# Unscaled rows in the gather table, and later sums in the last expert, of a one-core decoder step

**Profile.** How to read it: one execution, slowest core, us unless ns; L and a number is a source line. 1 busy time by engine, 2 the same in 40 slices (tenths; PEclk the granted TensorE clock), 3 DMA queues, 4 the chain that set the end, 5 groups by cost and what they waited for, 6 DMA issues and landing times.

```text
span 1452.3 us, 23996 instructions
## 1 busy us (share of the span) xinstructions
PE 1386.8 (95%) x8228; PEld 1266.7 (87%) x8228; DVE 1087.2 (75%) x1592; ACT 829.0 (57%) x1224; POOL 147.1 (10%) x175
## 2 busy tenths in 40 slices
PE   6999999899999999999999998995999999999986
PEld 6988899899999999999888998983888888888874
DVE  5678776967666664466786779665999998999877
ACT  4355557734433333343554586254888888888764
POOL 2000002401000000001000025022011011001000
PEclk9999999999999999999999999996999999999999
DMA  6443234444544444445333444485999999999992
GB/s 226 131 136 101 88 120 148 120 145 143 177 142 146 137 143 141 144 144 162 105 88 102 125 137 136 136 320 169 375 369 370 407 380 371 398 388 371 384 367 70
DMA packets 83591, 299.85 MB, mean 206 GB/s; under 512 B 9568, under 2 KB 10848, under 8 KB 83504
## 3 DMA queue, kind: packets, MB, share of 16 engines
q1 hardware_dynamic: 78192, 279.96, 56.1%
q0 software_dynamic: 5312, 18.72, 4.3%
HBM read 287.07 MB, written 11.58 MB: 206 GB/s over the span
## 4 chain that ended last, share of the span: by engine, by line
PE 56%; issue 26%; DVE 11%; POOL 3%; ACT 2%; DMA 2%; POOLq 0%; SPq 0%; DVEq 0%; ACTq 0%
PE ps L1369 17%; PE ps L1371 16%; PE ps L1370 16%; DVE wlo L871 3%; ACT whi L525 1%; DVE hs L1084 1%; DMA ysum<-ysum_d 1%; PE ps L1468 1%; POOL ysum_d L506 1%; POOL spare L478 1%; PE ps L1484 1%; DVE mwlo L936 1%; PE ps L1444 1%; PE ps L1493 1%; DVE ig L1071 1%
## 5 line engine op out<-in xcount | busy, mean ns | idle before, releaser
L871 DVE TENSOR_TENSOR wlo<-raw,whi 128x1024 fp32r<-128x1024 f32 x232 | 288.5, 1244 | 185.5 <-ACT whi L525 184.8
L525 ACT ACTIVATE whi<-raw 128x1024 fp32r<-128x1024 f32 x216 | 228.5, 1058 | 336.0 <-PE ps L1371 333.1
L936 DVE TENSOR_TENSOR mwlo<-mraw,mwhi 128x1024 fp32r<-128x1024 f32 x293 | 350.2, 1224 | 44.5 <-ACT mwhi L525 39.3
L525 ACT ACTIVATE mwhi<-mraw 128x1024 fp32r<-128x1024 f32 x293 | 307.4, 1060 | 74.8 <-PE ps L1657 72.4
L1369 PE MATMUL ps<-xuh,whi 128*128 128x336 f32 x576 | 185.5, 322 | 11.7 <-DVE xul L883 8.1
L1370 PE MATMUL ps<-xul,whi 128*128 128x336 f32 x576 | 183.3, 318 | 0.0
L1371 PE MATMUL ps<-xuh,wlo 128*128 128x336 f32 x576 | 183.1, 318 | 0.0
L1369 PE MATMUL ps<-xnh,whi 128*128 128x336 f32 x544 | 176.7, 325 | 4.8 <-DVE wlo L871 4.0
L1371 PE MATMUL ps<-xnh,wlo 128*128 128x336 f32 x544 | 172.5, 317 | 0.0
L1370 PE MATMUL ps<-xnl,whi 128*128 128x336 f32 x544 | 172.0, 316 | 0.0
L1655 PE MATMUL ps<-mwhi,xeh 128*128 128x512 f32 x384 | 153.8, 400 | 0.6 <-DVE xel L1298 0.6
(11 more groups left out here) (302 smaller groups left out, 2649.0 us busy)
## 6 DMA issues: line engine op xcount, KB each, us to landing
mraw<-w_moe SPq DMA_DIRECT2D x295, 512.0 KB, 7.8
raw<-w_mix SPq DMA_DIRECT2D x160, 512.0 KB, 3.6
raw<-w_ffn SPq DMA_DIRECT2D x72, 512.0 KB, 3.6
x<-x_in SPq DMA_DIRECT2D x4, 336.0 KB, 5.7
tok_d<-xt POOLq DMA_DIRECT2D x3, 448.0 KB, 5.0
ysum_d<-zero POOLq DMA_DIRECT2D x3, 448.0 KB, 6.1
ysum<-ysum_d POOLq DMA_DIRECT2D x3, 448.0 KB, 10.9
o_y<-nt SPq DMA_DIRECT2D x8, 168.0 KB, 1.9
```

The source lines that it names most:

```text
L525: return nc.scalar.activation(out, in_, ACT.Copy)
L871: v.tensor_tensor(wlo[c % SPLIT][:, :, :], raw[:, c % RING, :].rearrange("p (k n) -> p k n", n=P), f32(whi[c % SPLIT][:, :, :]), ALU.subtr ...
L936: v.tensor_tensor(mwlo[q % MRING][:, :, :], mraw[:, q % MRING, :].rearrange("p (k n) -> p k n", n=512), f32(mwhi[q % MSPLIT][:, :, :]), AL ...
```

**Timings so far.**

| what | value |
|---|---|
| time, median of 3 runs | 1454.37 us (1453.67 to 1454.45) |
| profiled execution: time, span | 1454.13 us, 1452.3 us |
| PE busy | 1386.8 us (95%) |
| DVE, ACT, POOL busy | 1087.2, 829.0, 147.1 us |
| mean granted TensorE clock | 0.986 |
| DMA over the span | 299.85 MB, 206 GB/s |

**Computes.**

```python
def rmsnorm(x, g):
    y = x * lax.rsqrt(jnp.mean(x * x, axis=-1, keepdims=True) + RMS_EPS)
    return y * g

def swiglu(h, w_gate, w_up, w_down):           # 1024 -> 1536 -> 1024 in an expert
    return (jax.nn.silu(h @ w_gate) * (h @ w_up)) @ w_down

def moe_ffn(h, w_router, b_router, w_gate, w_up, w_down):   # h = rmsnorm(x, ln_ffn)
    logits = h @ w_router + b_router
    top_v, top_i = lax.top_k(logits, 2)
    top_w = jax.nn.softmax(top_v, axis=-1)
    combine = jnp.sum(jax.nn.one_hot(top_i, 8) * top_w[..., None], axis=-2)
    out = 0
    for e in range(8):
        out = out + combine[..., e:e + 1] * swiglu(h, w_gate[e], w_up[e], w_down[e])
    return out                                  # x + out, then rmsnorm(x, ln_final)
```

**Change tried.**

- The table holds unscaled rows. Each row is written in two halves; the first half (features 0 to 511) as soon as it is turned, during the last projection, the second after it. GpSimd no longer scales.
- Top-k works on logits times the row's root. The reciprocal roots travel, split in two parts, with the combine weights through the small matmul that finds an expert's rows, and ScalarE and VectorE apply them per slot at the SiLU and at the product with the up projection.
- TensorE runs 12 filler matmuls before the mask and 12 more before the first gather's rows. The first product of an expert waits for the high rows only; its third pass waits for the low rows.
- In the eighth expert the sums of the other seven are turned after chunk 27 instead of after chunk 15, and added to `x` at eight successive chunks. The last down projection is computed one half of the outputs at a time. The last three splits of the ring, and the wait for all additions, are moved behind the final additions.
- The ring has 24 chunks, six of them loaded later. One `ys` buffer instead of two. The `ysum_d` table is zeroed after the second gather.

```diff
-MRING, MSPLIT, LEAD = 18, 8, 7
-N_OWN, N_PREF = 2, 6
+MRING, MSPLIT, LEAD = 24, 8, 7
+N_OWN, N_EARLY = 2, 18
+NR = 6
+N_WARM = 12
...
             for j in range(MRING):
-                sy.dma_start(mraw[:, j, :], w_moe[j]).then_inc(mraw_loaded[j], 16)
+                if j == N_EARLY:
+                    sy.wait_ge(pe_chunk, BASE[1] + N_MIX)
+                if j == N_EARLY + 1:
+                    sy.wait_ge(logits_mm, 1)
+                if j == N_EARLY + 2:
+                    sy.wait_ge(tok_written, 16 * (2 * NT + 1))
+                sy.dma_start(mraw[j][:, :], w_moe[j]).then_inc(mraw_loaded[j], 16)
...
-            pool.wait_ge(rt_ready, 1)
-            for t in range(NT):
-                pool.wait_ge(tok_a, t + 1)
-                pool.tensor_scalar(xt[0:TR, t, 0:512], xt[0:TR, t, 0:512], rt3[0:TR, t:t + 1], None, ALU.mult).then_inc(tok_scaled, 1)
-            for t in range(NT):
-                pool.wait_ge(tok_scaled, t + 1)
-                pool.wait_ge(tok_b, t + 1)
-                pool.dma_start(tok_d[TR * t:TR * t + TR, :], xt[0:TR, t, :]).then_inc(tok_written, 16)
+            for half, copied in ((0, tok_a), (1, tok_b)):
+                for t in range(NT):
+                    pool.wait_ge(copied, t + 1)
+                    pool.dma_start(tok_d[TR * t:TR * t + TR, 512 * half:512 * half + 512], xt[0:TR, t, 512 * half:512 * half + 512])\
+                        .then_inc(tok_written, 16)
...
+            act.wait_ge(tok_mm, KD)
+            for t in range(NT):
+                copy(xt[0:TR, t, 512:D], ps[TOK_BANK[NT + t]][0:TR, :]).then_inc(tok_b, 1)
             act.wait_ge(logits_mm, 1)
...
-                        nc.scalar.activation(esg[:, :], ps[0][:, :], ACT.Silu).then_inc(m_silu, 1)
+                        nc.scalar.activation(esg[:, :], ps[0][:, :], ACT.Silu, scale=scales[:, 2 * e + 1:2 * e + 2]).then_inc(m_silu, 1)
...
                 for h in range(2):
-                    dst = yeh if e == NE - 1 else ys[e % 2]
+                    if last and h == 0:
+                        act.wait_ge(y_half, r + 1)
+                    else:
+                        act.wait_ge(mpe_chunk, r * N_MOE + (e * N_EXP + N_EXP))
+                    dst = yeh if last else ys
                     nc.scalar.activation(dst[:, 512 * h:512 * h + 512], ps[2 + h][:, :], ACT.Copy,
-                                         scale=cws[:, e:e + 1]).then_inc(ye_hi if e == NE - 1 else ye_done, 1)
+                                         scale=scales[:, 2 * e:2 * e + 1]).then_inc(ye_hi if last else ye_done, 1)
+                if last:
+                    for j in range(N_EXP - 3, N_EXP):
+                        mhi(e * N_EXP + j + LEAD, r)
...
-                    if e == NE - 1 and 17 <= j <= 31 and j % 2:
-                        m = (j - 17) // 2
+                    if last and 26 <= j <= 33:
+                        m = j - 26
                         ve.wait_ge(ysum_mm, r * KD + (m + 1))
                         v.tensor_tensor(x[:, m, :], ps[5 + m % 3][:, 0:T], x[:, m, :], ALU.add).then_inc(m_add, 1)
...
+            def keep_clock():
+                for n in range(N_WARM):
+                    mm(ps[1][:, :], onesr[:, :], mwhi[0][:, n % 2, :], start=True, stop=True)
+            pe.wait_ge(x_added, 3 * KD)
+            keep_clock()
             pe.wait_ge(mask_ready, 1)
...
             slot_rows(0).then_inc(idx_mm, 1)
+            keep_clock()
...
+                def down_by_halves(j0):
+                    b = (3 * e + 2) % 2
+                    pe.wait_ge(ht_lo, r * (3 * NE) + (3 * e + 3))
+                    for h in range(2):
+                        for d in range(4):
+                            pe.wait_ge(mlo_done, r * N_MOE + (c0 + j0 + d + 1))
+                            ins = passes(j0 + d, hth[b][:, d, :], htl[b][:, d, :], ps[2 + h][:, :], h, False, d == 3)
+                            if h:
+                                ins.then_inc(mpe_chunk, 1)
+                            elif d == 3:
+                                ins.then_inc(y_half, 1)
...
-                if last:
-                    pe.wait_ge(st_evac, r + 1)
-                    sums(0)
-                    sums(1)
                 down(16, 0, range(4))
...
+                up(24, 2)
                 if last:
-                    sums(4)
-                    sums(5)
-                up(24, 2)
-                if not last:
+                    sums(0)
+                    sums(1)
+                    sums(2)
+                else:
                     turn_rows(e + 1, 1, r)
                 down(28, 1, range(2))
                 turn_hidden(2)
                 if last:
+                    sums(3)
+                    sums(4)
+                down(28, 1, range(2, 4))
+                if last:
+                    sums(5)
                     sums(6)
                     sums(7)
-                down(28, 1, range(2, 4))
-                down(32, 2, range(3))
-                if last:
                     pe.wait_ge(sel_built, r * NE + (NE + 1))
                     pe.wait_ge(m_add, r * (2 * KD) + KD)
                     slot_rows(0).then_inc(idx_mm, 1)
-                down(32, 2, range(3, 4))
-                if last:
-                    pe.wait_ge(ye_lo, r * 2 + 2)
+                    down_by_halves(32)
                     for m in range(KD):
+                        if m % 4 == 0:
+                            pe.wait_ge(ye_lo, r * 2 + (m // 4 + 1))
...
-                    pe.wait_ge(m_add, r * (2 * KD) + 2 * KD)
+                else:
+                    down(32, 2, range(4))
```

More of the change, by code:

```diff
@@ L169, in build_step @@
         ut = at("ut", [P, T], F32, XC_ + 6720)
-        mraw = at("mraw", [P, MRING, CH], F32, 54272)
-        mwlo = [at(f"mwlo{i}", [P, 2, 512], F32R, 54272 + 4096 * i) for i in range(MRING)]
+        mraw_at = [54272 + 4096 * i + (32768 if i >= N_EARLY else 0) for i in range(MRING)]
+        mraw = [at(f"mraw{i}", [P, CH], F32, a) for i, a in enumerate(mraw_at)]
+        mwlo = [at(f"mwlo{i}", [P, 2, 512], F32R, a) for i, a in enumerate(mraw_at)]
         mwhi = [at(f"mwhi{i}", [P, 2, 512], F32R, 128000 + 4096 * i) for i in range(MSPLIT)]
@@ L180, in build_step @@
         htl = [at(f"htl{i}", [P, 4, SLOTS], F32R, 41472 + 4096 * i) for i in range(2)]
[L181 to L184, removed]
+        ys = at("ys", [P, D], F32, 47616)
+        yeh = at("yeh", [P, D], F32R, 47616)
+        yel = at("yel", [P, D], F32R, 14848)
         selt = at("selt", [P, T], F32R, 51712)
@@ L204, in build_step @@
         stout = at("stout", [P, STATE_OUT], F32, o); o += STATE_OUT * 4
-        qt = at("qt", [P, (TP - 256 + TS) * 8], F32, o); o += 2560
+        qt = at("qt", [P, (TP - 256 + TS) * 8], F32, o)
+        sel = at("sel", [P, NT, SLOTS], F32R, o)
+        spare = at("spare", [P, 32], F32, o + 1536); o += 2560
         def small(name, n, dt=F32):
@@ L491, in _ @@
             with pool.Fori(0, n_rounds) as r:
[L492 to L495, removed]
                 for e in range(NE):
                     gather(e + 1, r)
+                    if e == 0:
+                        for t in range(NT):
+                            pool.dma_start(ysum_d[TR * t:TR * t + TR, :].rearrange("p (a f) -> p a f", f=P),
+                                           zeros[0:TR]).then_inc(zero_done, 16)
+                        pool.dma_start(ysum_d[DUMP:DUMP + SLOTS, :].rearrange("p (a f) -> p a f", f=P), zeros).then_inc(zero_done, 16)
                     if e < NE - 1:
@@ L784, in _ @@
                                  bias=eps[0:TR, :], scale=1.0 / D).then_inc(rms3_done, 1)
[L785 to L791, removed]
             act.wait_ge(top_gap, 1)
             nc.scalar.activation(e2[0:TR, :], dlt[0:TR, :], ACT.Exp).then_inc(top_exp, 1)
+            mhi(6)
             act.wait_ge(rounds_ready, 1)
@@ L808, in expert @@
                     high_rows(0, 1, r)
+                last = e == NE - 1
                 for j in range(N_EXP):
-                    mhi(e * N_EXP + j + LEAD, r)
+                    if not (last and j >= N_EXP - 3):
+                        mhi(e * N_EXP + j + LEAD, r)
                     if j in (3, 11, 23):
@@ L815, in expert @@
                             act.wait_ge(m_h, r * (3 * NE) + n)
-                        nc.scalar.activation(esg[:, :], ps[0][:, :], ACT.Silu).then_inc(m_silu, 1)
+                        if e == 0:
+                            act.wait_ge(cw_ready, r + 2)
+                        else:
+                            act.wait_ge(idx_ready, r * NE + (e + 1))
+                        nc.scalar.activation(esg[:, :], ps[0][:, :], ACT.Silu, scale=scales[:, 2 * e + 1:2 * e + 2]).then_inc(m_silu, 1)
                     if j in (12, 24, 30):
@@ L820, in expert @@
                         copy(hth[n % 2][:, :, :], ps[4][:, :].rearrange("p (k n) -> p k n", k=4)).then_inc(ht_hi, 1)
-                    if e < NE - 1 and j in (20, 28):
+                    if not last and j in (20, 28):
```

(115 more changed lines are left out.)

42 lines of the change are left out of this document (21 added, 21 removed).

**Outcome.** Faster: a run takes 0.51% less time than it did.

| | before | changed |
|---|---|---|
| time, median (5 runs each) | 1454.28 us (1453.61 to 1454.45) | 1445.73 us (1444.89 to 1450.44) |
| profiled execution: time, span | 1454.13, 1452.3 us | 1444.89, 1443.1 us |
| PE, DVE busy | 1386.8, 1087.2 us | 1390.0, 1086.1 us |
| mean granted TensorE clock | 0.986 | 0.992 |

The ratio is 0.9949 (95% interval 0.9933 to 0.9965): the change is faster by 8.55 us in the medians and by 7.4 us in the means of the five runs, with 5.1 to 9.7 us inside the interval.

The account below looks back on a forecast made before the run. The 427 us of expert work were taken as bound by TensorE, so only their two ends and one wait in the last expert could change. -6.5 - 5.7 + 4.7 - 2.1 = -9.6 us, or 1444.8 us; range 1440.5 to 1449.5 us.

Parts of the forecast that it names:

- the early table: Front end: with unscaled rows written earlier, the gather follows the row numbers by about half a microsecond, some 5 us earlier.
- the end: Kernel's end: halves hide one half's evacuation, final sums need not wait for the last addition; net -2.1 us.
- the weight loads: Front end: added weight loads may take back 1 us of the gather's some 5 us earlier start.
- the clock's term: Front end: filler matmuls hold the clock for 12 matmuls behind the idle time; up to 2.5 us, counted 1.5.
- the stall in the last expert: Expert eight: VectorE finishes eight packed additions about 4 us after TensorE reaches the last down projection; +4.7 us.
- The front end: TensorE's wait for the gathered rows and the slow matmuls behind it: -6.5 us together.
- the first product that no longer waits for the low parts: Front end: the first product starts without waiting for the low parts, 0.7 us.
- turning the sums later: Expert eight: the 4.3 us wait for the loaded sums goes; with the slow matmuls behind it, -5.7 us.
- The three late conversions on ScalarE: Kernel's end: they take back part of the gain there, counted within the net -2.1 us; no size of their own.
- the prediction's rival: Packed additions stall TensorE twice as long, clock falls, front wins nothing: about 1458 us; slower by over 0.2%: chance 0.03.

Follow-up runs that it names:

- no fillers: The changed kernel without its 24 filler matmuls: 1448.33 us (ratio 0.9960).
- late table: The changed kernel, but GpSimd begins the six table writes only once the expert mask is there: 1452.32 us (ratio 0.9993).

**Why the prediction was right, and which terms were off.**

The forecast was 1444.8 us, 9.6 us faster; measured were 1445.73 us, 8.55 us faster, and 7.33 us in the stretches of the two traces. It was right in direction and in size. Of its four parts the early table and the end came as forecast; the weight loads were mis-sized, the clock's term was met for another reason than the one given, the stall in the last expert hung on more than the packing named for it, and one loss was not seen.

*The main cause of the gain is the early table.* The prediction said that the gather would follow the row numbers once unscaled rows were written earlier. It starts 0.9 us behind them (half a microsecond was forecast), where it stood 5.7 us behind them before. With the six table writes alone held back until the router's choice was known, the changed kernel took 1452.32 us, within noise of the kernel before, and from the logits' copy to the final sum its trace was 5.9 us longer.

*The mis-sized term: weight loads beside the gather.* The prediction took 1 us off for them. The gathered rows took 8.2 us from the gather's start instead of 4.6, so 3.6 us went. With four 512 KB loads held until the rows had landed, they took 4.5 us again, and the kernel took 1441.80 us. The Trainium skill ("DMA: Bandwidth & Descriptors", section "Issuing engines are not separate DMA queues") says that transfers from SyncE and GpSimd run on the same 16 DMA engines and interleave; the trace agrees, with 8.2 us beside the loads against 4.5 without. The front end therefore gained 5.1 us, not 6.5 (the terms as the prediction states them add up to 6.2): 2.80 by the rows, 0.73 by the first product that no longer waits for the low parts (predicted 0.7), 1.60 inside expert one. The row numbers themselves came 1.6 us earlier, which was not forecast; without that luck the front would have gained less still.

*The clock came out in size by luck.* The prediction counted 1.5 us for filler matmuls that hold the clock, and 1.60 us came back in expert one: its first products ran at the lower of the two clock levels (granted 0.50) for 1.85 us instead of 5.2. But the fillers did not do it. With the 24 fillers alone left out, the slow stretch was 1.4 us, and from its first product on expert one took 44.15 us, against 44.38 us with them and 45.98 us in the kernel before. The length of the wait does not explain it alone either: behind waits for the rows of 9.5 us (no fillers), 10.25 us (late table) and 10.4 us (the kernel before), products ran slowly for 1.4, 3.5 and 5.2 us; behind waits of 4.2 to 5.6 us, in four kernels, for 1.4 to 2.2 us. Why it was longest in the kernel before stays open.

*The last expert: a gain returned.* Predicted were 5.7 us won by turning the sums later and 4.7 us given back by a stall on eight packed additions; the balance was 1.0 us, and 0.76 us was measured. The wait of 4.3 us for the loaded sums is gone, and a wait of 3.1 us for the additions, with products at half speed for 3.1 us behind it, took its place. The stall hangs less on the packing than on a matmul of 0.6 us that was moved ahead of the last down projection. Put between that projection's two halves, it waited 0.35 us, and the kernel took 1442.03 us. With the sums and additions alone put back early, so that nothing was packed, it still waited 2.2 us, the wait of 4.2 us for the sums came back, and the trace from the logits' copy to the final sum grew by 3.2 us, 2.9 of them in the last expert. (That kernel's time was 1452.04 us; 4.55 us of the difference in its profiled execution lie ahead of the logits' copy.)

*The end.* Predicted 2.1 us, measured 2.77 us between the last product and the final sum. The final sum starts on the first squares now, as forecast. With the halves and the dropped wait undone, the stretch from the last product to the final sum's end grew by 3.3 us, of which about 0.75 us was a clock that fell there; the kernel took 1450.01 us. The three late conversions on ScalarE, which the prediction let take part of the gain back, still cost up to 0.92 us: so long TensorE waits for the first squares, which stand behind them. That was not tried alone.

*Not forecast:* experts two to seven take 313.11 us instead of 311.78, 0.22 us for each. The rows name a wait of 0.17 us for the low parts of the hidden rows ahead of an expert's last down projection: its first product starts 0.52 to 0.56 us behind the product before it, where it took 0.33 to 0.36 us. VectorE's product for these rows grew from 0.68 to 0.75 us with the per-slot root in it. That this addition causes the wait was not tried. As for slower: the prediction's rival needed a stall twice as long and nothing won at the front; the stall was 3.1 us, and the front won 5.1 us.

**What to carry to other kernels.**

When a latency-bound transfer is brought forward, look at which bulk loads are released by the same event: here four loads ate 3.6 us of a 6.4 us earlier start, and holding them until the gather had landed cost nothing. A small instruction that joins two engines should stand where its engine still has work to do; moved by half a projection, the same wait fell from 3.1 to 0.35 us. And when gains are a few microseconds, count stretches from a common event of both traces, since the untouched start alone moved by up to 4.6 us between executions.

**What the runs showed of the hardware.**

Small VectorE operations were slower beside GpSimd. In the kernel before, while GpSimd scaled the rows (from 984.99 us, 4.66 us), three operations of 24 elements a partition took 0.57, 0.67 and 0.43 us, and their neighbours 0.18 us. From the kernel before (timeline of DVE):

```profile
985.13 0.57 DVE L1231 TENSOR_TENSOR lg<-lg,misc 112x24 f32<-112x24 f32 x1
...
986.17 0.18 DVE L1237 TENSOR_TENSOR eq<-eq,cst 112x24 f32<-112x24 f32 x1
...
986.60 0.67 DVE L1239 TENSOR_TENSOR oh<-cst,rk 112x24 f32<-112x24 f32 x1
```

Without GpSimd's scaling, in the changed kernel, all of them take 0.18 us, and with one operation fewer the mask comes 1.3 us earlier after the logits' copy. The Trainium skill ("SBUF — State Buffer", section "Who interferes with whom") says that a VectorE instruction with two SBUF inputs and a GpSimd instruction that reads SBUF contend for a port that the two engines share. The trace agrees for the three held rows, but the row at 986.17 also has two SBUF inputs and was not held.

How long products stay slow behind a wait differs between executions of the same instructions. Behind the same wait of 3.1 us for the additions it was 3.1 us in the changed kernel, 3.4 to 3.5 us in three others whose order of work is the same there, and 6.1 us in the one without fillers. Nor did waits of nearly one length end alike: behind 2.4 us ahead of the kernel before's last small products, and behind 2.2 us ahead of the last down projection with the sums put back early, the granted clock stayed at 1.00; behind 2.2 us ahead of the last small products with the end put back as it was, it fell to 0.50.
